# A fifth seven-product quad in the key and value blocks of an mLSTM layer

**Profile.** The page is one execution under the profiler, slowest core; times in us unless marked ns, Lnnn a source line. Parts: engine busy times, 40 slices in busy tenths (PEclk is TensorE's granted clock), DMA queues, the critical chain, the costliest instruction groups (busy, mean ns, idle before and its releaser), DMA issues.

```text
span 1743.6 us, 23455 instructions
## 1 busy us (share of the span) xinstructions
PE 1731.7 (99%) x8000; PEld 1438.6 (83%) x8000; DVE 1314.3 (75%) x1679; ACT 947.6 (54%) x1318; POOL 20.1 (1%) x33
## 2 busy tenths in 40 slices
PE   9999999999999999999999999999999999999997
PEld 7888888888888888888888888888888888888886
DVE  7557786576675656667888888788888988888876
ACT  7545554555565555544555555555555565464553
POOL 0000000000000000000000000000000000000000
PEclk9999999999999999999999999999999999999999
DMA  9657656545455454555656665666466656666674
GB/s 384 241 175 240 207 201 219 182 162 187 157 169 174 164 181 160 176 174 202 221 185 209 206 216 180 215 207 214 171 219 214 208 192 209 217 223 208 218 264 182
DMA packets 98325, 354.59 MB, mean 203 GB/s; under 512 B 10688, under 2 KB 11200, under 8 KB 97472
## 3 DMA queue, kind: packets, MB, share of 16 engines
q1 hardware_dynamic: 94480, 336.96, 56.8%
q10 hardware_dynamic: 3760, 16.52, 2.6%
HBM read 347.67 MB, written 5.77 MB: 203 GB/s over the span
## 4 chain that ended last, share of the span: by engine, by line
PE 99%; DMA 0%; DVE 0%; ACT 0%; DVEq 0%; POOLq 0%; issue 0%; SPq 0%; POOL 0%; ACTq 0%
PE acc_a L728 13%; PE acc_a L730 13%; PE acc_a L729 13%; PE acc_b L728 12%; PE acc_b L730 12%; PE acc_b L729 12%; PE bank_xy L730 3%; PE bank_xy L728 3%; PE bank_xy L729 3%; PE bank_z L730 2%; PE bank_z L728 2%; PE bank_z L729 2%; PE bank_v L730 1%; PE bank_v L729 1%; PE bank_v L728 1%; PE bank_z L1072 1%
## 5 line engine op out<-in xcount | busy, mean ns | idle before, releaser
L1782 DVE TENSOR_TENSOR w_split<-w_raw,w_split 128x1024 fp32r<-128x1024 f32 x495 | 600.0, 1223 | 262.6 <-ACT w_split L1260 252.3
L1260 ACT ACTIVATE w_split<-w_raw 128x1024 fp32r<-128x1024 f32 x494 | 518.5, 1056 | 369.3 <-PE acc_b L730 176.8
L728 PE MATMUL acc_a<-w_split,lhs_hi 128*128 128x512 f32 x968 | 379.4, 392 | 0.0
L730 PE MATMUL acc_a<-w_split,lhs_lo 128*128 128x512 f32 x968 | 377.2, 390 | 0.0
L729 PE MATMUL acc_a<-w_split,lhs_hi 128*128 128x512 f32 x968 | 377.2, 390 | 0.0
L728 PE MATMUL acc_b<-w_split,lhs_hi 128*128 128x512 f32 x890 | 348.4, 391 | 0.0
L730 PE MATMUL acc_b<-w_split,lhs_lo 128*128 128x512 f32 x890 | 346.7, 390 | 0.0
L729 PE MATMUL acc_b<-w_split,lhs_hi 128*128 128x512 f32 x890 | 346.5, 389 | 0.0
L730 PEld LDWEIGHTS acc_a<-w_split,lhs_lo 128*128 128x128 f32 x968 | 181.7, 188 | 38.5
L728 PEld LDWEIGHTS acc_a<-w_split,lhs_hi 128*128 128x128 f32 x968 | 181.8, 188 | 35.4 <-DVE w_split L1782 1.1
L729 PEld LDWEIGHTS acc_a<-w_split,lhs_hi 128*128 128x128 f32 x968 | 181.8, 188 | 33.9
(11 more groups left out here) (457 smaller groups left out, 2159.6 us busy)
## 6 DMA issues: line engine op xcount, KB each, us to landing
w_raw<-in_w_all SPq DMA_DIRECT2D x614, 512.0 KB
m_s_lo<-s_lo_kept ACTq DMA_DIRECT2D x4, 1536.0 KB, 7.2
wide<-in_x SPq DMA_DIRECT2D x8, 512.0 KB, 10.5
xres<-in_x ACTq DMA_DIRECT2D x8, 512.0 KB, 5.4
out_y<-wide SPq DMA_DIRECT2D x8, 512.0 KB, 3.6
gained_x<-in_x_cols_first SPq DMA_DIRECT2D x6, 512.0 KB, 7.7
toe<-in_toe_bias ACTq DMA_DIRECT2D x4, 512.0 KB, 5.1
gain_f<-in_final_norm_gain ACTq DMA_DIRECT2D x1, 2048.0 KB, 10.5
```

The lines of the kernel that those rows point to most:

```text
L728: pe.matmul(dst, a[0], b[0], start=start, stop=False)
L730: return pe.matmul(dst, a[1], b[0], start=False, stop=stop)
L1260: act.activation(w_hi[:, cols], w_raw[:, cols], ACT.Copy).then_inc(hi_done, 1)
L1782: dve.tensor_tensor(w_lo[:, cols], w_raw[:, cols], w_hi[:, cols].bitcast(F32), ALU.subtract).then_inc(lo_done, 1)
```

**Old kernel.**

| what | value |
|---|---|
| time, median of 3 runs (lowest to highest) | 1745.0 us (1744.74 to 1745.12) |
| the profiled execution: its own time, its span | 1745.41 us, 1743.6 us |
| TensorE busy | 1731.7 us, 99%, 8000 matmuls |
| VectorE busy | 1314.3 us, 75% |
| ScalarE busy | 947.6 us, 54% |
| share of TensorE in the chain that ended last | 99% |
| stretch 876.3 to 962.5 us (keys run of one head): TensorE, VectorE, ScalarE busy | 86.20, 72.42, 50.35 us |

**Reference program.**

```
h = rmsnorm(x, norm_gain)                        # x: (1, 256, 4096)
proj = h @ w_in
m_q, m_k, m_v, m_o, m_z, ... = split(proj)
q, k = split(silu(causal_conv([m_q, m_k], w_conv)))   # 4 taps over tokens
s = (q k^T) * decay                              # per head, 256 x 256, causal
num = s @ m_v
h_m = sigmoid(m_o) * num / max(|sum(s)|, exp(-m))
h_m = rmsnorm_per_head(h_m) * silu(m_z)
x = x + concat([h_m, attention(...)]) @ w_out    # w_out: 4096 x 4096
return rmsnorm(x, final_norm_gain)
```

**Change tried.** In the keys run of the three heads that the loop goes through, `FEW_V` goes from 4 to 5: a fifth quad is computed with seven products. `keys_first` orders the steps from this number. With 4, four single steps of the key block lead, and the quads stand at steps 4, 8, 12 and 16; with 5, two single steps lead and the quads stand at steps 2, 6, 10, 14 and 18. The slots of the small pieces in this run change too: the shared sums from 18 to 20, the own sum of the first block from 20 to 21, the transposes of the keys and with them each part of the convolution from 23 to 24, the gates' products of VectorE from (2, 6, 15) to (2, 9, 17), and the last slot of ScalarE's gate work from 4 to 5. The order of the weights in memory follows.

```diff
-FEW_V = 4
+FEW_V = 5
...
-GATES_KEYS, GATES_LAST = (0, 3, 4), (0, 2, 3)
-PRODUCTS_KEYS, PRODUCTS_LAST = (2, 6, 15), (1, 4, 5)
+GATES_KEYS, GATES_LAST = (0, 3, 5), (0, 2, 3)
+PRODUCTS_KEYS, PRODUCTS_LAST = (2, 9, 17), (1, 4, 5)
 SCORES, NUMERATOR = 0, 3
-SUMS_GATES, SUMS_KEYS = 28, 18
-CONV_V, CONV_KEYS = 1, 23
-OWN_KEYS = 20
+SUMS_GATES, SUMS_KEYS = 28, 20
+CONV_V, CONV_KEYS = 1, 24
+OWN_KEYS = 21
```

**After the run.** The edit hardly moved the run time (+0.41%).

The changed kernel took 1752.41 us (median of 6 runs, 1750.74 to 1752.71), the kernel before 1745.03 us beside it. The ratio is 1.0041, with a 95% interval of 1.003 to 1.0051: slower by 7.4 us, and above the range that was forecast.

The account below looks back on a forecast made before the run. TensorE was taken to bound the kernel, with no idle time: 1745.0 - 2.0 (fewer matmuls) + 3.3 (wait for qk_lo) = 1746.3 us. Predicted 1746.2 us, 8 times in 10 between 1743.0 and 1748.2 us.

Parts of the forecast that it names:

- Nine matmuls less are worth 2.0 us: Fifth quad in three heads: 21 matmuls in place of 24, 9 x 0.227 = 2.0 us less on TensorE.
- qk_lo comes too late by 1.1 us a head, 3.3 us in all: Next head's scores: qk_lo, behind the last weight split, ends near 962.0; TensorE wants it at 961.05.
- The case in which nothing waits: Strongest way to the other side: splits run a little ahead of TensorE, qk_lo is ready in time, 1743.0 us.
- The quads wait for nothing that counts: Fifth quad's last part: a wait of some tenths possible, but given nothing in the sum.
- a step or two of lead: Lead given to the fifth quad's last part, so its possible wait of some tenths counted nothing.
- The extra VectorE work is harmless: VectorE gets 4.6 us more per head; the sum has no term for it.

**Why the prediction was wrong.**

**The cause.** The changed kernel took 1752.4 us against 1745.0 us because two small pieces of work stood at a wrong place in the order of an engine, one a slot too early and one a slot too late, and TensorE, 99% of the chain that ended last, waited for both. The larger: in the keys run ScalarE's tanh of a gate, which waits for a chain through GpSimd, stood just ahead of the weight split of step 9. With this tanh alone put one slot later, behind that split, the kernel took 1745.64 us, 6.8 us less. The smaller: the low half of queries and keys (qk_lo) stood behind the last weight split of the run, and the next head's scores need it. With qk_lo alone one slot earlier the kernel took 1748.76 us, 3.65 us less. With both it took 1742.40 us, so the fifth quad itself is a gain of 2.7 us against the 1745.10 us of the kernel before.

- **Nine matmuls less are worth 2.0 us: right.** With both waits gone the kernel is 2.7 us faster than before. The part over 2.0 us agrees with 0.65 us of a small wait that the kernel before had ahead of a plain step (0.34 us between starts from 901.21 in one head, and likewise in the others), and that I had not seen; it was not tested by itself.
- **qk_lo comes too late by 1.1 us a head, 3.3 us in all: right.** The scores started 1.22 us after the matmul ahead of them in place of 0.23, 1.0 us later. With the transposes and the convolution, and qk_lo with them, moved to the same slot in the kernel before, with four quads, the loss was 3.3 us (1748.37 against 1745.10 us). It could be read from the old trace, as the split ahead of qk_lo starts as soon as TensorE frees its place in the ring. The case in which nothing waits, put at 1743.0 us, is near what the two edits reached (1742.40 us), and not what the change as made did.
- **The quads wait for nothing that counts, since VectorE has "a step or two of lead": wrong, and this is the step that failed.** The sum put at nothing what cost 6.4 us with qk_lo put back one slot (1748.76 - 1742.40) and 6.8 us without (1752.41 - 1745.64). The lead was well under a step: a step of twelve matmuls is 2.7 us of TensorE, and in the kernel before the fourth quad's last part ended at 919.63, 1.1 us ahead of its product at 920.72. What the runs showed in its place is VectorE late in the quads, after standing idle for ScalarE. I compared VectorE's work with TensorE's time and did not follow ScalarE, whose split VectorE needs for each step, through the new order. There the squares of the gate moved from 887.69 to 891.35 us, behind the preparation of a quad that now stands at step 6; hr and the tanh followed; and the tanh, which the change had moved from slot 4 to slot 5, kept the split of step 9 until 896.34. VectorE idled 2.54 us, finished the third quad's last part at 905.85, and TensorE waited for it at 905.02 (0.88 us between starts) after smaller waits at 898.29 and 901.32. The tanh's own wait was 1.48 us in both kernels; only what stood behind it differed.
- **The extra VectorE work is harmless: right, but its size, put at 4.6 us a head, was too large.** VectorE was busy 11.8 us longer over the three heads, 3.9 us a head. In the keys run of the kernel with both edits it was busy 75.17 of 86.20 us, and the profile shows no wait of TensorE there; between 780 and 1320 us the pairs of matmuls over 0.28 us apart sum to 1.72 us above 0.227 us, against 2.70 us in the kernel before.
- **The sum.** The forecast's own terms gave 1746.3 us, and it named 1746.2. With the measured terms it is 1745.1 - 2.0 - 0.65 + 3.3 + 6.4 = 1752.1 us: 3.3 from the later slot in the kernel before, 6.4 from the tanh (1748.76 - 1742.40). Measured were 1752.4 us. The 6.4 us come from the changed kernel itself, so the sum tests only the other terms. The two edits overlap a little: 3.65 + 6.8 is 10.4 us, and together they won 10.0.

The Trainium skill says, on the page "PSUM — Partial Sum Buffer", section "Engine vs sequencer instructions", that the queues of ScalarE, VectorE and GpSimd are strict first-in, first-out. The trace agrees: the split of step 9 ran only at 896.34, as soon as the tanh ahead of it was done, while with the tanh behind it the splits of steps 8 and 9 ran back to back from 892.51 to 894.51 us, so its data had been there.

The Trainium skill, on the page "Perfetto Trace Analysis", section "Identifying the Most-Contended Engine", says that the busy share of the matmuls is no good measure of how close a kernel is to its limit. The trace agrees: TensorE shows 99% busy at 1743.6 and at 1750.8 us of span, and the distances between starts told the difference.

**What to carry to other kernels.**

When steps of a hand-made schedule move, follow every engine's queue through the new order, and not only the one that gets more work: a piece that waits for a slow chain belongs behind the split that a busy engine needs next, or ahead of one during which that engine has other work. Compare a trace with the new one by the idle time of the engine that feeds the limiting one, here 2.54 us of VectorE right before it was late. An engine at 99% with pipelined instructions can still lose microseconds; read the distance between starts.

**What the runs showed that I had not expected.**

- A wait of TensorE in the quads costs more than its gap. After it the second matmul starts 0.33 to 0.34 us after the first and not 0.227 (901.55 to 901.88 before, 905.90 to 906.24 after, where the first is also shown 0.50 us long), and some later ones 0.23 to 0.24. The waits in the quads, listed as 1.8 us in the summary of waits, went with a loss of 6.4 us; the rest lies in these later starts, in the smaller waits around them and in gaps at the transposes of the keys.
- The same wait of 1.48 us in ScalarE's queue stood in both kernels. Before, with a quad behind it, the trace shows no wait of TensorE in the quads but the 0.65 us in three heads named above; after, with a plain split behind it, it led to the larger loss.
- The tanh that waits for `hr` does not read it. The wait is a semaphore wait in the kernel, and no run has tried to do without it.
